# Per-head RMS norm of a retention block: row sums with single-column matmuls and a diagonal broadcast, in place of split sums over a full bank

## The edit

In each retention head the split of the squares is dropped. Five fp32 matmuls take the squares as weights and one column of ones as the moving operand, and give one column of sums for each block of 128 tokens (tokens on partitions). Root and reciprocal work on 128x4 and 64x1 values. VectorE multiplies the identity by the factors into `r_diag`, and two fp32 matmuls of ones with `r_diag` put the factors into all rows of `A[1]` and `A[2]`; VectorE multiplies from there. The order of ScalarE's root and its weight split is changed, and the next head waits for `y2s`. The sample tokens' keys and values are no longer loaded a second time (`r_two`): two transposes and two fp32 matmuls with the identity write the two halves of `A[2]`. In each differential head the sum over the two halves of the squares moves from a VectorE addition into a second accumulating fp32 matmul.

```diff
-                for i in range(2):
-                    pool.dma_start(r_two[h % 2][:, :, i, :], zr[h][:, 1:3, TP:T]).then_inc(r_zin_full[h % 2], 16)
...
-                act.wait_ge(R_ACT.sem, R_ACT.before("sh", h))
-                R_ACT.did(nc.scalar.activation(r_sqh[:], r_sq[:], ACT.Copy), "sh")
+                act.wait_ge(R_PE.sem, R_PE.of("cs", h))
+                act.wait_ge(R_ACT.sem, R_ACT.before("rt", h))
+                R_ACT.did(nc.scalar.activation(r_rms[:, 0:PC], A[0][:, TS:TS + PC], ACT.Sqrt, bias=eps[:], scale=1.0 / P), "rt")
+                act.wait_ge(R_ACT.sem, R_ACT.before("rts", h))
+                R_ACT.did(nc.scalar.activation(r_rms[0:TS, PC:NT], A[0][0:TS, TS + PC:TS + NT], ACT.Sqrt,
+                                               bias=eps[0:TS, :], scale=1.0 / P), "rts")
                 if h < RF:
                     split(S_IN + ZD + 4 * HT + 2 * h + 2, G_IN + ZD + 4 * HT + 2 * h + 1)
                 else:
                     split(S_OUT + 2 * (h - RF) + 2, G_OUT + 4 * (h - RF) + 2)
-                act.wait_ge(R_PE.sem, R_PE.of("cs", h))
-                act.wait_ge(R_ACT.sem, R_ACT.before("rt", h))
-                R_ACT.did(nc.scalar.activation(r_rms[:, 0:TP], A[1][:], ACT.Sqrt, bias=eps[:], scale=1.0 / P), "rt")
-                act.wait_ge(R_ACT.sem, R_ACT.before("rts", h))
-                R_ACT.did(nc.scalar.activation(r_rms[:, TP:T], A[2][:, 0:TS], ACT.Sqrt, bias=eps[:], scale=1.0 / P), "rts")
-                act.wait_ge(R_DVE.sem, R_DVE.of("y2", h))
+                act.wait_ge(R_DVE.sem, R_DVE.of("y2s", h))
...
-                D_DVE.did(V.tensor_tensor(d_sq[:, 0, 0:TP], d_sq[:, 0, 0:TP], d_sq[:, 1, 0:TP], ALU.add), "sa")
...
-                after(R_ACT, "sh", h)
-                ready("sl")
-                own("sl", V.tensor_tensor(r_sql[:], r_sq[:], r_sqh[:].bitcast(F32), ALU.subtract))
+
+                after(R_ACT, "rts", h)
+                ready("rcp")
+                own("rcp", V.reciprocal(r_rms[:, 0:PC], r_rms[:, 0:PC]))
+                ready("rcps")
+                own("rcps", V.reciprocal(r_rms[0:TS, PC:NT], r_rms[0:TS, PC:NT]))
+                ready("diag")
+                own("diag", V.tensor_tensor(r_diag[:, 0:TP].rearrange("p (c t) -> p c t", c=PC), ident.unsqueeze(1).to_broadcast([P, PC, P]),
+                                            r_rms[:, 0:PC].unsqueeze(2).to_broadcast([P, PC, P]), ALU.mult))
+                ready("diags")
+                own("diags", V.tensor_scalar(r_diag[0:TS, TP:T], ident[0:TS, 0:TS], r_rms[0:TS, PC:NT], None, ALU.mult))
...
-                after(R_ACT, "rts", h)
-                ready("rcp")
-                own("rcp", V.reciprocal(r_rms[:], r_rms[:]))
-                after(R_DVE, "rcp", h)
-                own("y2", V.tensor_tensor(r_y[:], r_y[:], r_rms[:], ALU.mult))
+                after(R_PE, "bc", h)
+                ready("y2")
+                own("y2", V.tensor_tensor(r_y[:, 0:TP], r_y[:, 0:TP], A[1][:], ALU.mult))
+                ready("y2s")
+                own("y2s", V.tensor_tensor(r_y[:, TP:T], r_y[:, TP:T], A[2][:, 0:TS], ALU.mult))
...
-                D_PE.did(M(A[0][:], ones[:], d_sq[:, 0, 0:TP], start=True, stop=True), "ss")
+                after(D_ACT, "sq", h)
+                for e in range(2):
+                    ins = M(A[0][:], ones[:], d_sq[:, e, 0:TP], start=e == 0, stop=e == 1)
+                D_PE.did(ins, "ss")
...
-                    after(R_DVE, "y1s", h - 1)
-                    after(R_ACT, "rts", h - 1)
-                pe.wait_ge(r_zin_full[h % 2], 48 * (h // 2 + 1))
+                    after(R_DVE, "y2s", h - 1)
+                pe.wait_ge(r_zin_full[h % 2], 16 * (h // 2 + 1))
...
-                for i in range(2):
-                    ins = turn(A[2][:, i * P:(i + 1) * P], r_two[h % 2][:, i, :, :].rearrange("p a t -> p (a t)"))
-                R_PA.did(ins, "st")
+                turn(A[2][0:TS, 0:P], r_k[:, TP:T])
+                turn(A[2][0:TS, P:2 * P], r_w[:, TP:T])
+                M(A[2][TS:P, 0:P], r_k[:, TP:T], ident, start=True, stop=True, tile_position=(0, TS))
+                R_PA.did(M(A[2][TS:P, P:2 * P], r_w[:, TP:T], ident, start=True, stop=True, tile_position=(0, TS)), "st")
...
-                after(R_DVE, "sl", h)
-                M(A[1][:], r_one[:], r_sqh[:, 0:TP], start=True, stop=False)
-                M(A[1][:], r_one[:], r_sql[:, 0:TP], start=False, stop=True)
-                M(A[2][:, 0:TS], r_one[:], r_sqh[:, TP:T], start=True, stop=False)
-                R_PE.did(M(A[2][:, 0:TS], r_one[:], r_sql[:, TP:T], start=False, stop=True), "cs")
-                fill(5, 6, 7)
+                after(R_ACT, "sqs", h)
+                for c in range(NT):
+                    c0, rows = tok(c)
+                    ins = M(A[0][0:rows, TS + c:TS + c + 1], r_sq[:, c0:c0 + rows], ones[:, 0:1], start=True, stop=True)
+                R_PE.did(ins, "cs")
+                fill(5)
+                after(R_DVE, "diags", h)
+                M(A[1][:], ones[:], r_diag[:, 0:TP], start=True, stop=True)
+                R_PE.did(M(A[2][:, 0:TS], ones[0:TS, :], r_diag[0:TS, TP:T], start=True, stop=True), "bc")
+                fill(6, 7)
```

More of the change, by code:

```diff
@@ L285, in program @@
         r_v = sb("r_v", [P, NT, P], F32, st)
-        r_one = sb("r_one", [P, P], F32R, st)
-        r_two = [sb(f"r_two{b}", [P, 2, 2, TS], F32, st) for b in range(2)]
         r_tab = [r_tab0, sb("r_tab1", [P, R_W], F32, st)]
@@ L290, in program @@
         r_qd = sb("r_qd", [P, T], F32, st)
[L291 to L294, removed]
+        r_att = sb("r_att", [P, TP + TS], F32, st)
         r_s = sb("r_s", [P, PC, P], F32, st)
@@ L299, in program @@
         r_snew = sb("r_snew", [P, DB, P], F32, st)
[L300 to L304, removed]
+        r_sq = sb("r_sq", [P, T], F32, st)
+        r_rms = sb("r_rms", [P, NT], F32, st)
+        r_diag = sb("r_diag", [P, T], F32, st)
         r_gate = sb("r_gate", [P, T], F32, st)
@@ L421, in program @@
         R_ROT = Steps(sem("r_rot"), "u")
-        R_DVE = Steps(sem("r_dve"), "qd qp kd kds vs att atts vbd s0 s1 s2 s3 sn0 sn1 ot sl y1 y1s rcp y2 lo")
-        R_ACT = Steps(sem("r_act"), "v gate sq sqs sh rt rts hi")
+        R_DVE = Steps(sem("r_dve"), "qd qp kd kds vs att atts vbd s0 s1 s2 s3 sn0 sn1 ot rcp rcps diag diags y1 y1s y2 y2s lo")
+        R_ACT = Steps(sem("r_act"), "v gate sq sqs rt rts hi")
         R_PA = Steps(sem("r_pa"), "kt vt st att atts")
-        R_PE = Steps(sem("r_pe"), "m sn o ot os cs")
+        R_PE = Steps(sem("r_pe"), "m sn o ot os cs bc")
         r_zin_full = [sem(f"r_zin_full{b}") for b in range(2)]
@@ L444, in program @@
         D_DVE = Steps(sem("d_dve"), "q0 q1 " + " ".join(dn)
-                      + " o0 o1 smask snm sbias sa sr srl dsel ats0 ats1 atn ot os")
+                      + " o0 o1 smask snm sbias sr srl dsel ats0 ats1 atn ot os")
         D_ACT = Steps(sem("d_act"), " ".join(f"kv{c}" for c in range(NT)) + " " + " ".join(f"exp{s}" for s in range(8))
@@ L1501, in d_head @@
                 D_DVE.did(V.tensor_scalar(d_bias[:, 8:9], d_nm[:, 8:9], -SCALE, None, ALU.mult), "sbias")
-                after(D_ACT, "sq", h)
-                dve.wait_ge(D_DVE.sem, D_DVE.before("sa", h))
-                D_DVE.did(V.tensor_tensor(d_sq[:, 0, 0:TP], d_sq[:, 0, 0:TP], d_sq[:, 1, 0:TP], ALU.add), "sa")
                 after(D_ACT, "sexp", h)
@@ L1560, in ready @@
                     dve.wait_ge(R_DVE.sem, R_DVE.before(name, h))
-                dve.wait_ge(r_zin_full[h % 2], 48 * (h // 2 + 1))
+                dve.wait_ge(r_zin_full[h % 2], 16 * (h // 2 + 1))
                 dve.wait_ge(r_in[h % 2], 32 * (h // 2 + 1))
@@ L1581, in r_head @@
                 after(R_PA, "att", h)
-                if h:
-                    after(R_PE, "cs", h - 1)
                 ready("att")
@@ L1622, in r_head @@
                     lo(S_OUT + 2 * (h - RF) + 1, 1)
-                    part_take(4 * (h - RF) + 1)
-                after(R_ACT, "sh", h)
-                ready("sl")
-                own("sl", V.tensor_tensor(r_sql[:], r_sq[:], r_sqh[:].bitcast(F32), ALU.subtract))
+                after(R_ACT, "rts", h)
[8 more added lines that the diff above has]
+                own("diags", V.tensor_scalar(r_diag[0:TS, TP:T], ident[0:TS, 0:TS], r_rms[0:TS, PC:NT], None, ALU.mult))
                 ready("y1")
@@ L1636, in r_head @@
                 else:
+                    part_take(4 * (h - RF) + 1)
                     lo(S_OUT + 2 * (h - RF) + 2, 0)
-                after(R_ACT, "rts", h)
-                ready("rcp")
-                own("rcp", V.reciprocal(r_rms[:], r_rms[:]))
-                after(R_DVE, "rcp", h)
-                own("y2", V.tensor_tensor(r_y[:], r_y[:], r_rms[:], ALU.mult))
+                after(R_PE, "bc", h)
[3 more added lines that the diff above has]
+                own("y2s", V.tensor_tensor(r_y[:, TP:T], r_y[:, TP:T], A[2][:, 0:TS], ALU.mult))
                 after(R_ACT, "hi", h)
@@ L1654, in _ @@
```

(3 more changed lines are left out.)

## The computation

```python
def retention_chunkwise(q, k, v, s0, chunk):
...
    def step(s, inp):
        qc, kc, vc = inp
        att = jnp.einsum('bihd,bjhd->bhij', qc, kc) * dmat[None]
        o = jnp.einsum('bhij,bjhe->bihe', att, vc) + jnp.einsum('bihd,bhde->bihe', qc, s) * q_decay
        s = s * chunk_decay + jnp.einsum('bjhd,bjhe->bhde', kc * k_decay, vc)
        return s, o
...
def retention_out(o, gate):
    B, L, H, dv = o.shape
    y = o * lax.rsqrt(jnp.mean(o * o, axis=-1, keepdims=True) + EPS)
    return y.reshape(B, L, H * dv) * jax.nn.silu(gate.astype(F32))

def diff_head_out(o, g, lam_init):
    B, L, H, dv = o.shape
    y = o * lax.rsqrt(jnp.mean(o * o, axis=-1, keepdims=True) + EPS) * g.astype(F32) * (1.0 - lam_init)
    return y.reshape(B, L, H * dv)
```

## Baseline

| | before |
|---|---|
| median time | 3049.89 us |
| profiled execution, its own time | 3050.64 us |
| its span | 3048.8 us |
| TensorE matmul busy | 2988.0 us (98%) |
| TensorE weight load busy | 2735.4 us (90%) |
| VectorE busy | 1300.3 us (43%) |
| ScalarE busy | 788.7 us (26%) |
| TensorE's share of the chain that ended last | 90% |
| mean granted TensorE clock | 0.993 |

### Its profile

The page is one execution under the profiler, slowest core; times in us unless marked ns, Lnnn a source line. Parts: engine busy times, 40 slices in busy tenths (PEclk is TensorE's granted clock), DMA queues, the critical chain, the costliest instruction groups (busy, mean ns, idle before and its releaser), DMA issues.

```text
span 3048.8 us, 48281 instructions
## 1 busy us (share of the span) xinstructions
PE 2988.0 (98%) x19986; PEld 2735.4 (90%) x19986; DVE 1300.3 (43%) x1876; ACT 788.7 (26%) x954; POOL 160.5 (5%) x270
## 2 busy tenths in 40 slices
PE   7999999999999999999999999999999999999998
PEld 7899999899899998788989889899898898998977
DVE  5544255455565646566333333333323233233235
ACT  6311123322332333434212112122121121221222
POOL 0000002312312010000000000000000000000000
PEclk9999999999999999999999999999999999999999
DMA  5533535545757452523222222222222222322232
GB/s 186 160 106 106 151 113 167 172 134 172 224 173 240 155 204 79 153 74 118 92 79 73 93 73 83 86 79 83 83 82 83 83 83 83 83 83 83 83 147 88
DMA packets 366679, 357.25 MB, mean 117 GB/s; under 512 B 9702, under 2 KB 296668, under 8 KB 364412
## 3 DMA queue, kind: packets, MB, share of 16 engines
q1 hardware_dynamic: 344696, 269.18, 29.1%
q0 software_dynamic: 21664, 86.75, 8.4%
q10 hardware_dynamic: 228, 0.06, 0.0%
HBM read 307.72 MB, written 48.23 MB: 117 GB/s over the span
## 4 chain that ended last, share of the span: by engine, by line
PE 90%; issue 3%; DVE 3%; DMA 1%; POOL 1%; ACT 1%; DVEq 0%; POOLq 0%; ACTq 0%
PE gemm L2023 55%; PE aux L2630 7%; PE aux L2631 7%; PE aux L2632 7%; PE gemm L2635 2%; PE gemm L2634 2%; PE aux L2132 1%; PE gemm L2109 1%; PE aux L2023 1%; DMA d_vp<-in_cache_diff_v 1%; PE aux L2172 1%; PE aux L2188 1%; DVE act_lo L1276 1%; DMA g_row<-in_norm_mlp_post 1%; PE gemm L2052 0%
## 5 line engine op out<-in xcount | busy, mean ns | idle before, releaser
L2023 PE MATMUL gemm<-act_hi,w_hi 128*128 128x288 f32 x4496 | 982.1, 300 | 3.5 <-DVE act_lo L1724 2.7
L2023 PE MATMUL gemm<-act_hi,w_lo 128*128 128x288 f32 x4496 | 963.2, 296 | 0.0
L2023 PE MATMUL gemm<-act_lo,w_hi 128*128 128x288 f32 x4496 | 963.2, 296 | 0.0
L2023 PEld LDWEIGHTS gemm<-act_hi,w_hi 128*128 128x128 f32 x4496 | 723.0, 189 | 34.4 <-issue 23.2
L2023 PEld LDWEIGHTS gemm<-act_hi,w_lo 128*128 128x128 f32 x4496 | 725.0, 189 | 0.0
L2023 PEld LDWEIGHTS gemm<-act_lo,w_hi 128*128 128x128 f32 x4496 | 724.9, 189 | 0.0
L1259 DVE TENSOR_TENSOR w_lo<-w_raw,w_hi 128x2048 fp32r<-128x2048 f32 x214 | 490.0, 2290 | 467.7 <-ACT w_hi L1204 325.9
L2630 PE MATMUL aux<-w_hi,u_hi 128*128 128x512 f32 x1024 | 399.7, 390 | 6.3 <-DVE w_lo L1259 6.3
L2632 PE MATMUL aux<-w_lo,u_hi 128*128 128x512 f32 x1024 | 398.9, 390 | 0.0
L2631 PE MATMUL aux<-w_hi,u_lo 128*128 128x512 f32 x1024 | 398.9, 390 | 0.0
L1204 ACT ACTIVATE w_hi<-w_raw 128x2048 fp32r<-128x2048 f32 x63 | 120.6, 1914 | 539.5 <-PE aux L2632 539.5
(11 more groups left out here) (345 smaller groups left out, 2084.8 us busy)
## 6 DMA issues: line engine op xcount, KB each, us to landing
w_raw<-in_w_mlp_up SPq DMA_DIRECT2D x64, 1024.0 KB, 6.5
w_raw<-in_w_mlp_down SPq DMA_DIRECT2D x64, 1024.0 KB, 5.1
w_raw<-in_w_in SPq DMA_DIRECT2D x56, 1024.0 KB, 5.8
w_raw<-in_w_out SPq DMA_DIRECT2D x16, 1024.0 KB, 6.4
z_scratch<-z_out SPq DMA_DIRECT2D x56, 288.0 KB, 2.1
r_zin<-z_scratch POOLq DMA_DIRECT2D x8, 1152.0 KB, 6.2
d_z<-z_scratch POOLq DMA_DIRECT2D x12, 576.0 KB, 7.7
xin<-in_x_prompt POOLq DMA_DIRECT2D x6, 1024.0 KB, 7.7
```

The lines of the kernel that those rows point to most:

```text
L2023: ins = M(out[half][:, 0:TH], w[b][:, cols], x[:, k, half * TH:(half + 1) * TH], start=first and n == 0, stop=last and n == 2)
```

## Expected

TensorE was taken to bound both changed stages. Retention norm 13 us, sample transposes 3.7 us and differential norm 3.5 us, less 2 us of vanishing waits, gave +18 us, 3068 us, expected between 3058 and 3077 us.

## Timing with the edit

| | before | after |
|---|---|---|
| median time | 3050.26 us (measured beside the changed kernel) | 3071.09 us (3070.48 to 3072.06) |
| profiled execution, its own time | 3050.64 us | 3070.05 us |
| its span | 3048.8 us | 3067.4 us |
| VectorE busy | 1300.3 us | 1271.5 us |
| ScalarE busy | 788.7 us | 779.0 us |

What follows compares the result with a forecast made beforehand.

Steps and rivals of the forecast that it cites:

- the passes that the change adds to TensorE: Both changed stages: TensorE bounds them, so every pass added to it lengthens the run; +18 us in all, less vanishing waits.
- the retention norm: Each retention head: five single-column matmuls and the broadcast take 2.25 us for 0.62 us, +1.6 us, +13 us in eight heads.
- the sample transposes: Start of each retention head: two passes become two plus four, +0.46 us, +3.7 us in eight heads, less if halves overlap.
- the differential sum: Differential norm: one more 512-column fp32 matmul in each of four heads, +0.9 us each, +3.5 us.
- off the path: Retention stage: nearly all VectorE savings gain nothing; only TensorE's 2.0 us wait for r_kd, behind the reciprocal, should vanish.
- The new chain: Retention norm, from sums to diagonal: shorter than the piece of projection covering it, about 3.2 us, with little to spare.
- The single-column sums: Retention norm: five fp32 matmuls of one column, ten passes at 0.115 us set by weights, not columns; 1.15 us a head.
- The broadcast: Retention norm: one fp32 matmul of 512 columns, about 0.9 us, plus two small passes, 0.2 us, in each head.
- The other way out: On TensorE: added passes hide in overlap with neighbouring loads, only waits on VectorE disappear; about 3047 us; faster got chance 0.04.

## Looking back

### Why the prediction came out right, and which of its terms were too small

- **The main cause is the passes that the change adds to TensorE, and it was named.** Forecast were +18 us, to 3068 us; the kernel went from 3050.26 to 3071.09 us, +20.8 us. Distances in the two traces give +14.2 us for the retention norm, +5.4 us for the sample transposes and +3.4 us for the differential sum, less 2.3 us of waits that vanish: +20.7 us. Over the whole stretch the traces show +20.2 us, so the near-perfect agreement of that sum is partly luck. Built one at a time, the three parts cost 12.0, 3.8 and 4.3 us (with the waits that each recovers), 20.1 us together. Doubling the single-column matmuls alone added 1.18 us to every head.
- **VectorE was judged off the path, rightly.** Its relief was priced at the 2.0 us that TensorE visibly waited for it. Cutting its 3.75 us reciprocal to 0.18 us in the otherwise unchanged kernel took 29 us off its busy time, and 2.2 us off the measured time (interval from 5.5 us faster to no change). Of the 2.0 us, 0.4 us stayed: they are in the first head, with no such reciprocal before it, so only the rest sat behind the reciprocal as forecast. The 29 us of freed busy time were worth the waits that ended on it, no more.
- **The new chain (sums, root, reciprocal, diagonal, broadcast) was judged to fit behind one piece of projection, about 3.2 us, rightly**, and with more to spare than the "little" of the forecast: the diagonal was ready at 864.53 us, and TensorE came to the broadcast at 865.75 us. TensorE waited for nothing new, and the heads of the changed kernel follow each other at 36.76 or 36.77 us.
- **The single-column sums were expected at 1.15 us a head and took 1.08 us.** The step that held here was to price a small fp32 matmul by its passes and not by its columns: passes with 128 weight columns start 0.11 us apart with one column moving and with 128. (The ten passes took 1.35 us with 128 columns moving, but the 0.27 us more are at the first pass and around the two that have 64 weight columns.) The Trainium skill, page "TensorE: Matmul & The Clock Gate", section "LDWEIGHTS (loading the stationary operand)", puts a weight load at its number of columns divided by 1.2 in ns, which gives an estimate of 107 ns for 128 columns. The distance of 0.11 us in this trace is close to it.
- **Two terms were mis-sized, and they make most of the miss of 3 us.** The miss is within the interval of the measured difference (17.4 to 25.3 us); the two terms are read from the traces. The broadcast was forecast at 1.1 us and took 1.31 us, and the sample transposes at +0.46 us a head and cost +0.68 us, together +3.4 us in eight heads, against 0.6 us less for the single-column sums. Both were summed by the pass, at the price of a stream of like passes. But the small broadcast matmul uses 64 rows between matmuls of 128, and with all 128 rows used the stretch fell from 1.31 to 1.00 us in every head: the change of shape costs about as much as three small passes. For the transposes two breaks are seen, 0.2 us in front of the first 64-column weight load of the new matmuls and 0.17 us behind the last, in each of the eight heads (total, times, longest, us, of the weight loads' waits):

```profile
PEld aux L2323 <- issue: 1.6, 8, 0.2
PEld aux L2326 <- issue: 1.4, 8, 0.2
```

Width alone does not make them, for the other 64-column weight load of the head has no such break:

```profile
839.64 0.19 PEld L2328 LDWEIGHTS aux<-r_zin 128*64 128x64 f32 x2
```

What sets the new matmuls apart from it is their place in the array (`tile_position=(0, TS)`, from column 64 on). No run varied that, so the cause of this part stays open.

- **The differential sum was forecast at +0.9 us a head, +3.5 us in all, and cost +0.86 us a head, +3.4 us.** The row of 0.95 us that it rests on would have given 3.8 us. Net of 0.6 us less waiting on DMA loads the stage grew by about 2.9 us.
- **The other way out, that the added passes hide in overlap with neighbouring loads and only the waits vanish, did not come about.** It was put at about 3047 us, where its own 2.0 us give 3048 us. With the single-column sums run twice each head took 1.18 us longer, so nothing was hidden.

### What to carry to other kernels

Where one engine is busy without a break, price a change by what it adds to that engine, read as distances between starts in a trace, and credit relief of the others only with the waits that end on them: here 29 us of VectorE bought about 2 us, a gain not clear of zero, and 0.6 us of cheap matmuls became 2.4 us. A matmul that moves one column is not cheap: at two fp32 passes with 128 weight columns each it cost 0.22 us, so data used as weights pays for its own loading. When a matmul that uses half of the rows sits among matmuls that use all, count the change too, or fill it up to the full rows.

### What the runs showed of the hardware that was not expected

- Five fp32 matmuls of one column each took four fifths of the time of the same five with 128 columns (1.08 and 1.35 us). Between passes with 128 weight columns there is no difference at all: their starts lie 0.11 us apart in both.
- A 64-row matmul set between 128-row ones cost 0.31 us more than the same matmul with 128 rows, half of whose rows were zeros.
- Two fp32 matmuls with 64 weight columns, placed from column 64 of the array on, had a pause of 0.20 us before their first weight load and of 0.17 us behind them; one with 64 weight columns placed from column 0 had none.
- With twenty single-column passes in a row (2.3 us), the granted clock stood at 1.00 through them and fell to 0.50, from the 2.4 to the 1.2 GHz level, in the projection matmuls behind them, in two heads of eight, although TensorE counts as fully busy all the time; each of the two heads took 1.5 us longer. With ten in a row it stayed at 1.00 in the whole stage of the profiled execution. Why only two of the heads met it was not tried.
